# A sixth pair of gate tiles by seven half products in the two gated layers of an fp32 transformer kernel

### What is the reference?

```python
def gmlp_mixer(h, w_in, ln_g, ln_b, w_s, b_s, w_out):
    B, S, _ = h.shape
    z = jax.nn.gelu(h @ w_in)
    u, v = jnp.split(z, 2, axis=-1)
    v = layernorm(v, ln_g, ln_b)
    n = S // GM_CHUNK
    v = v.reshape(B, n, GM_CHUNK, GM_GROUPS, GM_GROUP_DIM)
    mask = jnp.tril(jnp.ones((GM_CHUNK, GM_CHUNK), dtype=bool))
    ws = jnp.where(mask[None], w_s, jnp.zeros_like(w_s))
    sv = jnp.einsum('gts,bnsgd->bntgd', ws, v) + b_s.T[None, None, :, :, None]
    y = u * sv.reshape(B, S, GM_INNER)
    return y @ w_out
```

### Which lines change?

The pair of tiles 2 and 3 joins the paired ones, so that each of the two gated layers has six pairs (tiles 2 to 13) and four single tiles (0, 1, 14, 15). The DVE loop over the pairs has six steps in place of five, and deals groups 0 to 6 over them; the first two sums for the output projection move behind the fifth pair.

```diff
-GM_PAIRED = range(4, 14, 2)
+GM_PAIRED = range(2, 14, 2)
...
                             combined(g, high[:, p % 2]).then_inc(sem("freed_dve"), 1)
-                            for m in ((0,), (1,), (2, 3), (4, 5), (6,))[p]:
+                            for m in ((0,), (1,), (2,), (3,), (4, 5), (6,))[p]:
                                 mixed(m)
                                 gated(m)
                             if p + 2 < len(lin.pairs):
                                 up_weights()
-                            if p == 3:
+                            if p == len(lin.pairs) - 2:
                                 down_weights(f"gm_out{i}")
                                 down_weights(f"gm_out{i}")
```

### What did one profiled run look like?

The page is one execution under the profiler, slowest core; times in us unless marked ns, Lnnn a source line. Parts: engine busy times, 40 slices in busy tenths (PEclk is TensorE's granted clock), DMA queues, the critical chain, the costliest instruction groups (busy, mean ns, idle before and its releaser), DMA issues.

```text
span 2319.3 us, 44329 instructions
## 1 busy us (share of the span) xinstructions
PE 2284.2 (98%) x17396; PEld 2055.6 (89%) x17396; DVE 1751.3 (76%) x3714; ACT 543.7 (23%) x1379; POOL 190.8 (8%) x298
## 2 busy tenths in 40 slices
PE   8999999999999999999999999999999999999998
PEld 4478999656799997999998899997889998999998
DVE  5866997568579866869985499868869986667883
ACT  2232110027221112212212332122232212213220
POOL 0000101000001010011100011010012100001100
PEclk9999999999999999999999999999999999999999
DMA  6434777741457676468865488663269964446752
GB/s 250 156 128 163 262 275 257 276 166 56 167 221 274 233 281 227 147 209 264 261 247 191 143 240 259 232 230 142 82 191 286 282 253 167 157 169 182 206 179 75
DMA packets 136444, 474.62 MB, mean 205 GB/s; under 512 B 15296, under 2 KB 17472, under 8 KB 135872
## 3 DMA queue, kind: packets, MB, share of 16 engines
q1 hardware_dynamic: 95136, 339.22, 41.4%
q0 software_dynamic: 41120, 132.73, 18.8%
HBM read 470.84 MB, written 1.05 MB: 203 GB/s over the span
## 4 chain that ended last, share of the span: by engine, by line
PE 91%; DVE 6%; ACT 1%; issue 1%; DMA 1%; DVEq 0%; SPq 0%; ACTq 0%
PE pair L677 52%; PE bank L677 38%; PE bank L1142 1%; ACT h L1631 1%; PE bank L972 0%; DVE rstd L2067 0%; DVE arena L2843 0%; DMA adat<-adaw_dram 0%; DVE arena L2883 0%; DVE h L2070 0%; DVE arena L2879 0%; DVE arena L2251 0%; DVE arena L3254 0%; PE bank L1083 0%; DVE arena L2326 0%
## 5 line engine op out<-in xcount | busy, mean ns | idle before, releaser
L677 PE MATMUL pair<-arena,ring 128*128 128x128 f32 (+1 forms) x2840 | 389.9, 294 | 4.6 <-issue 2.0
L677 PE MATMUL bank<-arena 128*128 128x128 f32 (+2 forms) x3212 | 379.3, 280 | 3.0 <-DVE arena L2479 0.9
L677 PEld LDWEIGHTS pair<-arena,ring 128*128 128x128 f32 x2840 | 363.4, 192 | 21.1 <-issue 3.6
L677 PEld LDWEIGHTS bank<-arena 128*128 128x128 f32 (+1 forms) x3212 | 360.3, 187 | 18.2 <-issue 7.9
L677 PE MATMUL pair<-arena 128*128 128x128 f32 (+6 forms) x3058 | 347.9, 281 | 2.5 <-DVE arena L2198 1.0
L677 PEld LDWEIGHTS pair<-arena 128*128 128x128 f32 (+4 forms) x3058 | 319.9, 186 | 28.5 <-issue 17.4
L677 PE MATMUL bank<-arena,ring 128*128 128x128 f32 (+1 forms) x2548 | 307.5, 276 | 0.5 <-DVE arena L2251 0.3
L677 PEld LDWEIGHTS bank<-arena,ring 128*128 128x128 f32 x2548 | 295.7, 192 | 3.0 <-DVE arena L2251 0.7
L677 PE MATMUL pair<-h,ring 128*128 128x128 f32 (+1 forms) x2048 | 293.2, 298 | 3.5 <-DVE h L2070 1.8
L677 PEld LDWEIGHTS pair<-h,ring 128*128 128x128 f32 x2048 | 269.8, 192 | 16.3 <-issue 2.9
L2646 DVE CUSTOM_DVE_ANT_0 adat<-adat,crow,cols 128x1024 f32<-128x1024 f32 x192 | 243.0, 1277 | 48.3 <-DMA adat<-adaw_dram 48.1
(11 more groups left out here) (308 smaller groups left out, 2480.5 us busy)
## 6 DMA issues: line engine op xcount, KB each, us to landing
ring<-stream_dram SPq DMA_DIRECT2D x638, 512.0 KB, 5.0
adat<-adaw_dram POOLq DMA_DIRECT2D x192, 512.0 KB, 5.1
ring<-stream_dram POOLq DMA_DIRECT2D x80, 256.0 KB, 6.8
arena<-gmrows_dram POOLq DMA_DIRECT2D x1, 2560.0 KB, 10.4
arena<-gmrows_dram POOLq DMA_DIRECT2D x5, 512.0 KB, 8.6
arena<-cmpw_dram POOLq DMA_DIRECT2D x1, 2112.0 KB, 8.5
x<-x_in_dram SPq DMA_DIRECT2D x2, 512.0 KB, 4.5
arena<-mem_in_dram SPq DMA_DIRECT2D x1, 1024.0 KB, 9.2
```

Source lines behind the costliest of these rows:

```text
L677: return nc.tensor.matmul(out, lhsT, rhs, start=start, stop=stop)
```

### What were the times without the change?

| | before |
|---|---|
| median of 3 runs | 2320.57 us (2318.95 to 2321.98) |
| the profiled execution's own time | 2321.24 us |
| span of the profile | 2319.3 us |
| PE matmul busy | 2284.2 us, 98% |
| DVE busy | 1751.3 us, 76% |
| ACT busy | 543.7 us, 23% |
| PE share of the chain that ended last | 91% (DVE 6%) |
| PE busy 940 to 1000 us (gate and output of layer 0) | 10.00 of every 10 us |

### Did it help?

New time over old: 1.0032, so close to no change.

| | before | after |
|---|---|---|
| median | 2320.78 us (2318.95 to 2322.41, 8 runs) | 2328.19 us (2326.97 to 2329.70, 8 runs) |
| ratio after/before | | 1.0032, 95% interval 1.0022 to 1.0041 |
| span of the profile | 2319.3 us | 2326.2 us |
| first gate matmul to first output matmul, layer 0 | 59.13 us (923.17 to 982.30) | 62.96 us (922.85 to 985.81) |
| the same, layer 3 | 59.13 us (1987.84 to 2046.97) | 62.97 us (1990.98 to 2053.95) |

The kernel is slower by 0.32%. The two gate stages account for 3.83 + 3.84 = 7.67 us. Between them 1005.54 us before became 1005.17, behind them 272.33 us became 272.25, and ahead of the first 923.17 us became 922.85. The rest of the program is 0.77 us shorter in these two executions; none of the loss lies there.

A forecast was written before the change was run, and what follows sets the result against it. The prediction took PE to bound the gate stage: 4.4 us of waits against 0.55 saved gave +3.85 us in each of two layers, +7.7 in all, so 2328.2 us, range 2323.8 to 2331.0.

The forecast's parts named there:

- PE sets the pace in the gate stage and has no slack: In the gate stage PE is busy without a gap, DVE's work fits beside it, and nothing behind can win time back.
- The sixth pair saves PE about 0.55 us a layer: Pairing tiles 2 and 3: a pair takes 6.26 us against 6.7 to 6.8 for two single tiles, about 0.55 saved.
- Two waits for tiles 6 and 7, 0.6 us for PSUM banks and 1.3 us for sums: DVE leaves layer 0's normalisation at 942.44, banks free near 944.0, sums near 948.0; PE, there at 943.45, loses both times.
- 1.7 us for tiles 8 and 9, 0.8 us for tiles 10 and 11, then none: Sums follow mixing 1, 4.06 against PE's 2.7 us plus 0.35 handover; mixing 3 shortens the next; none from the fifth pair.
- Together 4.4 us lost, 3.85 net a layer, 7.7 in all: Sum of the gate-stage waits, 4.4 us, against 0.55 saved: +3.85 a layer, the same in layer 3, +7.7 us in all.
- The other side: waits further on swallow the delay: Later PE waits ended by DMA or another engine absorb the delay, leaving 2319.5 us; a result within 0.2% was given 0.15.
- The 0.35 us of handover: At tiles 8 and 9, some 0.35 us added to DVE's 4.06 against PE's 2.7 us, giving 1.7 us lost.

### Why was the prediction right?

The main cause: in DVE's program the weight sums for the pair after next stand behind the bias add of a group whose mixing PE now runs only behind the next pair. For tiles 8 and 9 DVE sits idle for 3.38 us until that mixing is done and ends the sums 4.07 us after the start of the bias add (952.37 to 956.44 us), while PE has only 2.7 us of other products in hand, and waits. Each gated layer became 3.83 us longer (59.13 to 62.96 us from the first gate matmul to the first output matmul), twice that is 7.67 us, and the kernel went from 2320.78 to 2328.19 us. With the mixing dealt one step later, and nothing else altered, it took 2320.57 us.

Step by step:

- *PE sets the pace in the gate stage and has no slack.* Right. Before, PE was busy for all 105.00 us around the first gated layer; after, for 101.57 us. Nothing later gave the delay back: the 1005 us between the two gated layers changed by 0.37 us, and what lies behind the second by 0.08.
- *The sixth pair saves PE about 0.55 us a layer.* Right in kind, a little low: with all gaps removed (half of the normalisation left out, and the mixing dealt one step later) the stage took 58.48 us, a saving of 0.65. A single tile had been taken as 3.35 us, from the starts of its loads; its matmuls take 3.46.
- *Two waits for tiles 6 and 7, 0.6 us for PSUM banks and 1.3 us for sums.* They cost 0.58 and 1.29 us, counted from the start of one group of PE's loads to the start of the next, less the 0.89 us that this takes with no wait. Both were put down to the late end of the normalisation, and there the reasoning was incomplete: with half of the normalisation left out, and the dealing of the change kept, one wait remained that cost 1.76 us, since the bias add then waits for the mixing instead. Two causes lay on top of each other: with the mixing dealt one step later alone the 0.58 us stay, and only removing both leaves no gap.
- *1.7 us for tiles 8 and 9, 0.8 us for tiles 10 and 11, then none.* They cost 1.75 and 0.87 us, and tiles 12 and 13 had no wait.
- *Together 4.4 us lost, 3.85 net a layer, 7.7 in all.* 4.48 us lost, 3.83 net, 7.67. The loss and the saving were each put 0.1 us too low, and the two errors cancel. That the median, 2328.19 us, fell within 0.01 us of the 2328.2 forecast is luck: the runs of one kernel spread over 2.7 to 3.5 us.
- *The other side: waits further on swallow the delay.* They did not: the kernel took 2328.19 us, where that would have given 2319.5.

The Trainium skill, on its page "PSUM — Partial Sum Buffer", section "Engine vs sequencer instructions", says that VectorE's queue is strict FIFO. The trace agrees: the sums for tiles 8 and 9 started at 953.71 us, 30.86 us after the first gate matmul, behind the bias add that had waited 3.38 us; with the mixing dealt one step later, and nothing else altered, the same sums started 26.06 us after it (948.64), so it was not their weights or buffers that held them up to 30.86. With five pairs as before, and only the bias adds of four groups a layer moved one step forward, ahead of sums that do not need them, the kernel took 2331.89 us and each gated layer 4.80 us more.

What the change could bring at most is small in any case. With the mixing dealt one step later, the wait for PSUM banks remains and costs 0.58 of the 0.65 us: the stage takes 59.06 us, 0.07 less than before. The normalisation ends 19.27 us after the first gate matmul with five pairs and with six (942.44 - 923.17 and 942.12 - 922.85). The sixth pair puts PE at that point earlier than DVE can free the banks.

### What carries over to other kernels?

When a loop gets one more step, check the index of every cross-engine wait in it: here the list on DVE was shifted by one against a list on PE that stayed, and each step began to wait for work one pair later. On an engine that waits in the order of its program, as VectorE did here, put what another engine needs soonest (the weight sums) ahead of what waits for that engine (the bias add). Compare the length of the stage, from one fixed instruction to another: 0.65 us a layer is plain there and invisible in medians that spread by 3 us.

### What did the runs show that was not expected?

The gap of 0.50 us ahead of tiles 6 and 7 is labelled "issue" in the profile, as if PE had waited for nothing. It followed DVE's last read of the PSUM banks (943.15 + 0.41 = 943.56 us, next load 943.64), and it vanished when DVE came to that read earlier, with half of the normalisation left out. This "issue" gap was a wait whose releaser the profile did not match.

The handovers were short: 0.05 us from the end of DVE's sums to PE's next load (947.55 to 947.60), 0.03 us from the end of a mixing to DVE's bias add (952.34 to 952.37). The 0.35 us of handover reckoned ahead of the change is right as the time in which PE is already at work on the next pair: 0.31 us from that pair's first load to the bias add (952.06 to 952.37), most of it the end of the mixing's last matmuls, and 0.05 us behind the sums (956.44 to 956.49).
